# First MLP of a transformer block: 16 of 22 up-projection pairs computed as seven half-width block products

**Profile.** One profiled execution on the slowest core, in us unless ns is written; L12 is line 12 of the kernel. 1 busy time (PEld: TensorE's weight loads), 2 busy tenths in 40 slices (PEclk: granted clock), 3 DMA queues, 4 the chain that ended last, 5 costly groups with the idle time before them and its releaser, 6 DMA issues.

```text
span 1716.8 us, 27243 instructions
## 1 busy us (share of the span) xinstructions
PE 1704.7 (99%) x9425; PEld 1440.6 (84%) x9425; DVE 1061.0 (62%) x2084; ACT 868.3 (51%) x1498; POOL 963.1 (56%) x1095
## 2 busy tenths in 40 slices
PE   9999999999999999999999999999999999999998
PEld 7778888888888778888989898977777889898988
DVE  6875755555311455568757575867776676757576
ACT  5665555555322444435545444546655554545355
POOL 5543655555555434357666666755554665656666
PEclk9999999999999999999999999999999999999999
DMA  5221333332334322223323323233322242333332
GB/s 192 74 68 61 100 98 98 97 93 93 108 95 137 104 68 83 74 74 123 99 98 99 105 96 106 64 128 116 105 97 70 87 133 91 109 99 98 99 98 74
DMA packets 48662, 167.91 MB, mean 98 GB/s; under 512 B 5376, under 2 KB 6672, under 8 KB 48528
## 3 DMA queue, kind: packets, MB, share of 16 engines
q1 hardware_dynamic: 48272, 166.05, 30.2%
q10 hardware_dynamic: 288, 0.52, 0.1%
HBM read 164.31 MB, written 2.24 MB: 97 GB/s over the span
## 4 chain that ended last, share of the span: by engine, by line
PE 90%; DVE 6%; ACT 2%; issue 1%; DMA 0%; POOL 0%; SPq 0%; DVEq 0%; ACTq 0%
PE bank L736 18%; PE bank L1444 6%; PE bank L1453 6%; PE bank L1445 6%; PE bank L661 5%; PE bank L660 5%; PE bank L666 5%; PE bank L1033 5%; PE bank L1034 5%; PE bank L1038 5%; PE bank L754 3%; PE bank L760 3%; PE bank L755 3%; PE bank L1086 2%; PE bank L1081 2%; PE bank L1080 2%
## 5 line engine op out<-in xcount | busy, mean ns | idle before, releaser
L507 POOL TENSOR_TENSOR w_lo<-stage,w_hi 128x256 fp32r<-128x256 f32 x872 | 672.2, 803 | 571.7 <-ACT w_hi L1506 317.5
L1506 ACT ACTIVATE w_hi<-stage 128x1024 fp32r<-128x1024 f32 x218 | 229.4, 1052 | 200.9 <-PE bank L1081 54.7
L660 PE MATMUL bank<-xn_hi,w_hi 128*128 128x512 f32 x544 | 211.8, 389 | 0.0
L661 PE MATMUL bank<-xn_lo,w_hi 128*128 128x512 f32 x544 | 211.7, 389 | 0.0
L736 PE MATMUL bank<-xn_hi,w_hi 128*128 128x512 f32 x464 | 189.1, 407 | 0.0
L736 PE MATMUL bank<-xn_lo,w_hi 128*128 128x512 f32 x464 | 181.8, 392 | 0.0
L2890 DVE TENSOR_TENSOR x<-x,bank 128x256 f32<-128x256 f32 (+1 forms) x217 | 97.4, 455 | 89.3 <-PE bank L1453 86.6
L1453 PE MATMUL bank<-arena 128*128 128x256 f32 x896 | 146.6, 283 | 0.0
L1033 PE MATMUL bank<-xn_hi,w_hi 128*128 128x512 f32 x352 | 137.1, 389 | 0.0
L1034 PE MATMUL bank<-xn_lo,w_hi 128*128 128x512 f32 x352 | 136.9, 389 | 0.0
L666 PE MATMUL bank<-xn_hi,w_lo 128*128 128x512 f32 x544 | 135.0, 389 | 0.0
(11 more groups left out here) (374 smaller groups left out, 3719.3 us busy)
## 6 DMA issues: line engine op xcount, KB each, us to landing
stage<-weights SPq DMA_DIRECT2D x219, 512.0 KB, 3.6
prob<-pairs SPq DMA_DIRECT2D x32, 512.0 KB, 3.6
stage<-pairs SPq DMA_DIRECT2D x32, 512.0 KB, 3.6
bias<-table SPq DMA_DIRECT2D x11, 896.0 KB, 6.4
out<-y SPq DMA_DIRECT2D x8, 256.0 KB, 2.2
x<-x_in SPq DMA_DIRECT2D x3, 512.0 KB, 7.6
bias<-swa_table SPq DMA_DIRECT2D x4, 256.0 KB, 4.4
con<-consts SPq DMA_DIRECT2D x1, 640.0 KB, 9.8
```

The source lines that it names most:

```text
L507: ins = nc.gpsimd.tensor_tensor(w_lo[:, p_, ks], stage[:, p_, ks], w_hi[:, p_, ks].bitcast(F32), ALU.subtract)
L660: pe.matmul(G[p_][:], w_hi[:, p_, k], hi[:, k], start=(first and k == ks[0]), stop=False)
L661: mm = pe.matmul(G[p_][:], w_hi[:, p_, k], lo[:, k], start=False, stop=False)
L1506: act.activation(w_hi[:, p_], stage[:, p_], ACT.Copy).then_inc(hi_ready, 1)
```

**Old kernel.**

| | before |
|---|---|
| time, median of 3 runs | 1718.95 us |
| profiled execution, its own time | 1718.6 us |
| its span in the profile | 1716.8 us |
| TensorE matmul busy | 1704.7 us, 99% |
| TensorE weight load busy | 1440.6 us, 84% |
| VectorE busy | 1061.0 us, 62% |
| ScalarE busy | 868.3 us, 51% |
| GpSimd busy | 963.1 us, 56% |
| mean granted TensorE clock | 0.999 |

**Computes.**

```python
D_MODEL, SEQ, D_FF, CONV_K = 1024, 512, 2816, 3

def causal_dwconv(u, w, b):
    K = w.shape[0]
    L = u.shape[1]
    up = jnp.pad(u, ((0, 0), (K - 1, 0), (0, 0)))
    out = up[:, 0:L] * w[0]
    for j in range(1, K):
        out = out + up[:, j:j + L] * w[j]
    return out + b

    h2 = rms_norm(x, ffn_norm)
    u = causal_dwconv(h2 @ w_up, conv_w, conv_b)
    a, bval = jnp.split(u, 2, axis=-1)
    return x + (jax.nn.silu(a) * bval) @ w_down
```

**Modification.** Six pairs stay as they were. For the other 16 the weights of a pair are four blocks (two halves of the contraction by two tiles) and the activations four (two halves of the contraction by two halves of the tokens), and seven products of block sums replace eight products of blocks. The sums and differences of the activations (the factors, scaled by `rstd` and the norm's weight) are made on VectorE and split by ScalarE, VectorE and GpSimd during the first four plain pairs. The weights of a group come from DRAM as two transfers; ScalarE copies one block to PSUM, VectorE makes four sums, ScalarE seven high parts, GpSimd five low parts and VectorE two. The results of the products are copied by ScalarE and added by VectorE into the banks that the convolution reads. GpSimd multiplies the gated blocks. The first eight gated blocks are split while products run, the others at the end, and the first output tile of the down projection uses the low parts of the gated blocks last.

```diff
-N_UP1 = 2 * NF1
+N_PLAIN = 6
+FACTORS_AT = [0, 1, 2, 3]
+Q_UP = NF1 - N_PLAIN
+N_UP1 = 2 * N_PLAIN
...
+UP_ORDER = [HI_A11, HI_S1, HI_A12, HI_S2, HI_S4, HI_A22, HI_S3]
+SLOT_ORDER = [HI_A11, HI_S1, HI_A12, HI_S2, HI_S4, HI_S3, HI_A22]
+UP_AT = {k: i + 1 for i, k in enumerate(UP_ORDER)}
+UP_HIGHS, UP_LOWS, UP_SUMS, UP_DONE, UP_ADDED = N_HIGH * Q_UP, 5 * Q_UP, N_SUM * Q_UP, N_PROD * Q_UP, 4 * Q_UP
+UP_FULL = [32 * ((Q_UP + 1) // 2), 32 * (Q_UP // 2)]
+UP_SUM = {HI_S1: 1, HI_S3: 2, HI_S2: 3, HI_S4: 4}
+UP_SUM_LOW = {HI_S1: 5, HI_S2: 6}
...
+            for q in range(Q_UP):
+                up_low(HI_S3, q)
+                if q == 0:
+                    up_low(HI_A22, 0)
+                if q + 1 < Q_UP:
+                    up_low(HI_A11, q + 1)
+                f_made_of(N_PLAIN + q - 1)
+                if q + 1 < Q_UP:
+                    for k in (HI_A12, HI_S4, HI_A22):
+                        up_low(k, q + 1)
+            for s_ in range(3):
+                down_split_lo(T_DOWN1 + s_)
...
+            def up_product(q, k):
+
+                region = R2 if k in (HI_A12, HI_A22) else R5 if k in (HI_S1, HI_S4) else R1[q % 2][:, 0:HS]
+                fresh = k in (HI_A11, HI_S1, HI_A12, HI_A22)
+                f = FACTORS[k]
+                pe.wait_ge(slot_high, UP_HIGH_AT[k, q])
+                if k == HI_A11:
+                    if q == 0:
+                        pe.wait_ge(ffh_ready, FFH_PREP)
+                        pe.wait_ge(ff_ready, FF_PREP)
+                        pe.wait_ge(tab_sb, 2)
+                    if q < 2:
+                        pe.wait_ge(conv_2, 2 * (N_PLAIN - 2) + q + 1)
+                    else:
+                        pe.wait_ge(up_moved, moved_at(q - 2, U3_COPY))
+                elif k == HI_S1:
+                    if q == 0:
+                        pe.wait_ge(factor_low, QUADS)
+                    else:
+                        pe.wait_ge(product_added, 4 * (q - 1) + C_01)
+                elif k == HI_A12 and q:
+                    pe.wait_ge(product_added, 4 * (q - 1) + C_10)
+                elif k == HI_S2:
+                    pe.wait_ge(up_moved, moved_at(q, P1_COPY))
+                elif k == HI_S4:
+                    pe.wait_ge(up_moved, moved_at(q, P5_COPY))
+                elif k == HI_A22:
+                    pe.wait_ge(product_added, 4 * q + C_00)
+                elif k == HI_S3:
+                    pe.wait_ge(up_moved, moved_at(q, U2_COPY))
+                for i in range(QUADS):
+                    w, cols = up_hi[k][:, i * P:(i + 1) * P], slice(i * HS, (i + 1) * HS)
+                    pe.matmul(region, w, factor[:, f, 0, cols], start=(fresh and i == 0), stop=False, skip_group_check=True)
+                    pe.matmul(region, w, factor[:, f, 1, cols], start=False, stop=False, skip_group_check=True)
+                if k in UP_SUM_LOW:
+                    pe.wait_ge(sum_made, N_SUM * q + UP_SUM_LOW[k])
+                else:
+                    pe.wait_ge(slot_low, UP_LOW_AT[k, q])
+                for i in range(QUADS):
+                    w, cols = up_lo[k][:, i * P:(i + 1) * P], slice(i * HS, (i + 1) * HS)
+                    mm = pe.matmul(region, w, factor[:, f, 0, cols], start=False, stop=(i == QUADS - 1), skip_group_check=True)
+                mm.then_inc(product_done, 1)
...
-            with pe.Fori(1, NF1 // 2) as i:
-                for j in range(2):
-                    pe.wait_ge(ff_ready, 2 * i + j - 1)
-                    up_tile(2 * i + (m + j), 0, 2 * j)
-                    pe.wait_ge(conv_2, 4 * i + (2 * j - 2))
-                    up_tile(2 * i + (m + j), 1, 2 * j + 1)
+            pe.wait_ge(evac[1], T_MLP1 // 2 + WO_HALVES)
+            up_tile(0, 1)
+            for i in range(1, N_PLAIN):
+                for p_ in range(2):
+                    up_tile(i, p_)
+            for q in range(Q_UP):
+                for k in UP_ORDER:
+                    up_product(q, k)
...
+                            pe.wait_ge(ffh_ready, FFH_PREP + f + 1)
+                        pe.matmul(G[d % 2][:], down_hi(t)[:, k], f1_hi[f], start=(f == 0), stop=False)
+                        if d:
+                            mm = pe.matmul(G[d % 2][:], down_hi(t)[:, k], f1_lo[f], start=False, stop=False)
+                    if d and ends:
                         mm.then_inc(hi_free, 1)
                     pe.wait_ge(lo_ready, t + 1)
                     for k, f in ks:
-                        mm = pe.matmul(G[d % 2][:], w_lo[:, p_, k], f1_hi[:, f], start=False, stop=(f == NF1 - 1))
+                        mm = pe.matmul(G[d % 2][:], down_lo(t)[:, k], f1_hi[f], start=False, stop=(d > 0 and f == NF1 - 1))
                     if ends:
                         mm.then_inc(tile_done, 1)
-                    elif f == NF1 - 1:
+                    elif d and f == NF1 - 1:
                         mm.then_inc(down_done, 1)
+                if d == 0:
+                    for s_, ks in pieces:
+                        for k, f in ks:
+                            if f in POOL_LOWS:
+                                pe.wait_ge(factor_low, QUADS + POOL_LOWS.index(f) + 1)
+                            else:
+                                pe.wait_ge(ff_ready, FF_PREP + DVE_LOWS.index(f) + 1)
+                            mm = pe.matmul(G[0][:], down_hi(T_DOWN1 + s_)[:, k], f1_lo[f], start=False, stop=(f == NF1 - 1))
+                        mm.then_inc(hi_free if ks[-1][0] == KD - 1 else down_done, 1)
...
+            def p1_copied(q):
+                act.wait_ge(product_done, N_PROD * q + UP_AT[HI_A11])
+                act.wait_ge(*((product_added, 4 * (q - 1) + C_00) if q else (up_moved, N_UP1)))
+                act.activation(p1_copy, R1[q % 2][:, 0:HS], ACT.Copy).then_inc(up_moved, 1)
+
+            def p5_copied(q):
+                act.wait_ge(product_done, N_PROD * q + UP_AT[HI_S1])
+                act.wait_ge(conv_2, 2 * (N_PLAIN + q))
+                if q == Q_UP - 1:
+                    act.wait_ge(sum_made, N_SUM * q + UP_SUM_LOW[HI_S1])
+                act.activation(up_bank(N_PLAIN + q, 1)[:, HS:S], R5, ACT.Copy).then_inc(up_moved, 1)
+
+            def u2_copied(q):
+                act.wait_ge(product_done, N_PROD * q + UP_AT[HI_S2])
+                if q:
+                    act.wait_ge(product_added, 4 * (q - 1) + C_01)
+                act.activation(u2_copy, R1[q % 2][:, 0:HS], ACT.Copy).then_inc(up_moved, 1)
+
+            def u3_copied(q):
+                act.wait_ge(product_done, N_PROD * q + UP_AT[HI_S3])
+                if q:
+                    act.wait_ge(product_added, 4 * (q - 1) + C_11)
+                act.activation(u3_copy, R1[q % 2][:, 0:HS], ACT.Copy).then_inc(up_moved, 1)
...
+            for q in range(Q_UP):
+                i, more = N_PLAIN + q, q + 1 < Q_UP
+                if q == 0:
+                    p1_copied(0)
+                    conv_0_of(i - 1, 1)
+                    up_high(HI_S3, 0)
+                    silu(i - 1)
+                    up_high(HI_A22, 0)
+                else:
+                    u3_copied(q - 1)
+                    silu(i - 1)
+                    up_high(HI_S3, q)
+                    p1_copied(q)
+                    if not more:
+                        down_split_hi(T_DOWN1)
+                    conv_0_of(i - 1, 1)
+                if more:
+                    up_high(HI_A11, q + 1)
+                p5_copied(q)
+                if more:
+                    up_high(HI_S1, q + 1)
+                    up_high(HI_A12, q + 1)
+                else:
+                    down_split_hi(T_DOWN1 + 1)
+                    for f in range(N_EARLY, 11):
+                        f_high(f)
+                u2_copied(q)
+                if more:
+                    up_high(HI_S2, q + 1)
+                    up_high(HI_S4, q + 1)
+                conv_0_of(i, 0)
+                if more:
+                    up_high(HI_A22, q + 1)
+                else:
+                    f_high(11)
+                if q + 2 < Q_UP:
+                    up_copy(q + 2)
+                if EARLY_AT <= q < EARLY_AT + N_EARLY:
+                    f_high(q - EARLY_AT)
+            down_split_hi(T_DOWN1 + 2)
+            u3_copied(Q_UP - 1)
...
+            def factors_first(k):
+
+                e = factor_parts[k % 2]
+                if k >= 2:
+                    dve.wait_ge(ffh_ready, 2 * (k - 1))
+                    dve.wait_ge(ff_ready, 2 * (k - 1))
+                    dve.wait_ge(factor_low, k - 1)
+                b11, b12, b21, b22, t1, t3, t2, t4 = parts(k)
+                dve.scalar_tensor_tensor(out=e[:, 0:S], in0=x[:, k], scalar=pcol("ffn_norm", k, k + 1), in1=rstd[:],
+                                         op0=ALU.mult, op1=ALU.mult)
+                dlink(dve.scalar_tensor_tensor(out=e[:, S:2 * S], in0=x[:, k + 4], scalar=pcol("ffn_norm", k + 4, k + 5), in1=rstd[:],
+                                               op0=ALU.mult, op1=ALU.mult))
```

(185 more changed lines are left out.)

306 lines of the change are left out of this document (243 added, 63 removed).

**Outcome.** The edit hardly moved the run time (+0.40%).

The changed kernel takes 1725.6 us (median of 5 runs, 1724.42 to 1727.87) against 1718.93 us: a ratio of 1.0040, 95% interval 1.0028 to 1.0052, so 0.4% slower. The profiled execution of it took 1724.42 us.

What follows compares the result with a forecast made beforehand. TensorE was taken to bound the up projection; 11.5 us saved there, less 5 us given back (ring 3, end 1.5, factors 0.5), made -6.5 us: 1712.5 us, range 1706.5 to 1722 us.

Steps and rivals of the forecast that it cites:

- The end: After the last group: last block still added, convolved, multiplied and split before the down projection's first sums finish, about 1.5 us more.
- The saving on TensorE: In 16 of 22 up-projection pairs: 84 products in 10.16 us instead of 10.88 us, 0.72 us each, 11.5 us saved.
- The factors during the first pairs: In the first pairs, before the groups: making the factors there may cost 0.5 us.
- The ring of VectorE and ScalarE: In the groups: VectorE nearly full, banks emptied only after a convolution needing the block before; 0.2 us each, 3 us in all.
- The strongest way to the other side: In the groups: VectorE and ScalarE waits make 11.2 us instead of 10.16 us, kernel about 1726 us; slower by over 0.2%: 0.22.

**Why the prediction was wrong.**

The forecast was 1712.5 us, a gain of 6.5 us; the kernel took 1725.6 us, a loss of 6.7 us. The main cause of the loss is that VectorE's work on the factors (the scaled sums and differences of the activations) was put into the first plain pairs: the six pairs that stay took 73.3 us instead of 67.1 us. With half of VectorE's factor work left out, and nothing else changed, they took 67.0 us and the kernel 1719.1 us, as much as before the change; with the factors spread over eight plain pairs these lost nothing either, and the kernel took 1720.2 us.

The forecast itself missed by about 13 us, and that has two parts of about the same size: 5.7 us in the plain pairs (6.2 us lost where 0.5 us was allowed) and 6.1 us in the groups (2.4 us gained where 11.5 - 3 = 8.5 us was expected). The end adds 0.5 us, and 0.9 us is the distance between the profiled execution and the median.

- **The saving on TensorE, 11.5 us for sixteen groups: right.** A group that nothing held took 84 x 0.12 = 10.1 us (its products start 0.12 us apart) against 10.88 us for a pair. With three edits together (half of VectorE's factor work left out, the first splits of the down weights moved behind the copies of the last group, the low parts of early gated blocks moved ahead of a convolution) the sixteen groups took 164.7 us against 174.0 us, and the kernel 1712.8 us. That kernel leaves out work that is needed; it shows that the gain on TensorE was there and that waits took it back.
- **The factors during the first pairs, "may cost 0.5 us": this step failed. It was 6.2 us.** VectorE's queue in a plain pair was never added up, as it was for the groups. With the factors VectorE is busy about 11.4 us and waits about 2.8 us for ScalarE in each such pair, so one takes 14.3 us, against 10.88 us on TensorE. The lag reaches TensorE by way of the weights: the scaling of a tile is late on VectorE, so ScalarE's convolution step is late (it waits 5.90 us for that scaling), and the split of the next weight tile stands behind it in ScalarE's queue. TensorE waits 1.00 us for a high part and 1.78 and 0.56 us for low parts. GpSimd, which makes the low parts, stood last in the longest of those waits, but its load was not the cause: it was itself idle for 3.19 us in each of three of the four pairs, waiting for a high part, and with all its operations kept and only VectorE's work halved the waits were gone.
- **The price of an operation in that stretch.** One factor product takes 0.74 us when GpSimd is idle and 1.22 us when GpSimd runs, while an operation with one input in PSUM keeps its price (0.69 us). The Trainium skill, page "SBUF — State Buffer", section "SBUF: two separate sides", says that a VectorE operation with two SBUF inputs and a GpSimd operation that reads SBUF exclude each other for the whole instruction. By that rule the trace agrees: both inputs of the product lie in SBUF, and 0.74 us became 1.22 us. The eight factor operations of the third pair took 7.55 us together. At the times that operations of their shapes took beside an idle GpSimd (0.74 us for 512 columns, 0.42 us for 256) they would take about 4.3 us and the pair about 11 us. This is an estimate and no run tested it alone; by it most of the 3.4 us above TensorE's time is the raised price, and adding up the queue at the prices of the groups would have shown little of the loss.
- **The ring of VectorE and ScalarE, 3 us in all: right in kind, and only part of the loss in the groups.** The ring is the round of copies, adds and convolutions that frees the banks. The groups lost 9.1 us of the expected 11.5 us (171.7 - 16 x 10.16). Seven groups waited 0.28 to 0.30 us each and took 10.59 us, about 3.4 us over 10.1 us in all; in these VectorE made the low part of an early gated block (one of the eight that are split while products run), 0.96 us, between a convolution and the adds that TensorE needs next. With that operation moved ahead of the convolution, where VectorE waits for ScalarE anyway, the seven waits were gone and the kernel took 1722.0 us. The first two groups waited 1.34 and 0.73 us; these two were not tested alone.
- **The last group: left out of the sum.** ScalarE stood 2.27 us behind a transfer of down weights with the copy that frees a bank behind it. TensorE waited 2.27 us and then ran 3.4 us at half clock, 1.7 us lost. With those splits moved behind the copies the groups took 3.9 us less and the kernel 1721.5 us.
- **The end, 1.5 us: 2.0 us.** Right in size. But part of each microsecond won ahead of it is lost there: with the groups shortened, the down projection took 122.4 to 126.0 us instead of 121.7 us, because the high parts of the gated blocks do not come earlier by as much as TensorE does. With the factors spread over eight pairs and the down splits moved as well, the kernel took 1718.5 us where 1716 to 1717.5 us was expected; in the one traced execution the down projection had 6.8 us at half clock.
- **The strongest way to the other side, 1726 us, had the right time by chance.** It put 11.2 us on each group. The groups took 10.7 us on the mean, less than a pair, and the loss lay ahead of them.

**What to carry to other kernels.**

Work that is moved "under" TensorE has to be added up for each engine in the stretch that it is moved to, with that engine's waits for others and with the times that operations take there beside the other engines, and the sum compared with TensorE's time; preparation ahead of a faster stage can cost more than the stage saves. An operation in an in-order queue is free only where that queue waits anyway: the low part of a gated block cost TensorE a wait in seven of eight groups behind the convolution and in none ahead of it. An operation that waits for a transfer should not stand ahead of the copy that frees a bank for TensorE.

**What the runs showed of the hardware.**

TensorE's clock fell to half after two of its short waits. After the wait of 1.78 us in the plain pairs the granted clock was 0.51 from 256.0 to 259.4 us, and it was 0.51 again from 437.1 to 440.5 us after the wait of 2.27 us in the last group, that is 1.2 GHz, the lower of its two levels, for nearly all of each stretch (the number before the DMA share):

```profile
256.00:259.40 3.40, 3.40 (x10) 2.38 (x9) 2.48 (x5) 1.72 (x2) 0.70 (x2) 0.51 0.47 154
...
437.10:440.50 3.40, 3.40 (x18) 3.40 (x18) 0.98 (x2) 2.79 (x6) 3.40 (x6) 0.51 0.00 0
```

The wait of 1.34 us was followed by no fall: the clock was 1.00 from 278.2 to 281.6 us. Nor was a wait of 1.80 us at the same place in the plain pairs, in the kernel with the low parts of early gated blocks moved ahead of the convolution, where the clock was 1.00 from 256 to 260 us. There the plain pairs took 73.3 us all the same, so in the plain pairs, where VectorE sets the pace, the half clock cost nothing that these two traces show. In the last group half the clock for 3.4 us is 1.7 us lost.
